# A hybrid HGRN2 and pooling block on 8 cores: moved DMA transposes and weight stores, a reordered second mixer, and the pooling map folded into the output weight

### What does this kernel compute?

```python
mod = c_act @ w_ada + b_ada                       # (B, 6D), c_act = silu(c)
sh_a, sc_a, gt_a, sh_m, sc_m, gt_m = split(mod, 6)
u = rmsnorm(h, norm_mix_w) * (1 + sc_a) + sh_a
q, f_logit, v, g, p = split(u @ w_in)             # 4 x 512 + 512 columns
o_rec = hgrn2(q, f_logit, v, g, lb, g_norm_w)
#   f = lb + (1-lb)*sigmoid(f_logit); k = 1-f; S_t = diag(f_t) S_{t-1} + k_t v_t^T (4 heads, 128x128, chunks of 32)
#   o_t = S_t^T (silu(q_t) / sqrt(128));  o_rec = rmsnorm(o) * g_norm_w * silu(g)
# pooling, group i of 4, window w = 2, 4, 8, 16:
pooled_i = (mean of the last min(t+1, w) rows of p_i) - p_i
mixed_i = pooled_i @ w_pool[i]                    # 128 x 128
o_pool = concat(mixed) * pool_scale
h = h + gt_a * (concat(o_rec, o_pool) @ w_out)
u = rmsnorm(h, norm_mlp_w) * (1 + sc_m) + sh_m
h = h + gt_m * (square(relu(u @ w_up)) @ w_down)  # 1024 -> 4096 -> 1024
out = rmsnorm(h, norm_final_w)
```

### What does the change do?

- MLP pieces are stored one tile later: even pieces in tile 1, odd ones in tile 2. So all 32 are cast from float32 in tiles 0 and 1, and 16 again in tile 2.
- Stores of eight mixer pieces in tile 0 (w_in 4 to 7, all of w_out) are held until the products of conditioning piece 9.
- The MLP ring takes its first two pieces into two spaces of hidT; the input rows of tile 1 are loaded ahead of MLP pieces 2 and 3.
- DMA transposes begin one tile later (first norm: tile 4, second norm and k: tile 3).
- The second mixer's stage A (t = 1) is given priorities that alternate with the UP products of tile 0; for every t > 0 the gates come before the heads. Tile 1's first statistics wait for tile 0's second norm.
- The pooling map and scale are multiplied into the pooling half of w_out once, in tile 0 (bank 3); `pool_g` with its product and eviction of every tile is gone, and the pooled values are evicted straight into ucT.

```diff
@@ -444,7 +444,6 @@
...
         ddv = lambda i, off, dims: cast(xn, F32, (2 + i) * TT + off, dims)
-        plv = lambda off, dims: cast(Et, BF16, off, dims)
         pbb = lambda i, off, dims: cast(pb[i], BF16, off, dims)
@@ -529,11 +528,12 @@
...
         MIX_SEQ = [("win", i) for i in (2, 0, 3, 1, 4, 5, 6, 7, 8, 9)] + [("wout", i) for i in range(4)]
+        MIX_REST = [("win", i) for i in (2, 0, 3, 1, 6, 7, 4, 5, 8, 9)] + [("wout", i) for i in range(4)]
         MLP_SEQ = [("wup", i) for i in range(16)] + [("wdn", i) for i in range(16)]
...
         casts = (xq(0) + [("c", "idn")] + ada(0, 1, 2, 3) + MIX_SEQ[:2] + [("c", "scanm")] + MIX_SEQ[2:4] + [("c", "cbt")]
-                 + MIX_SEQ[4:10] + [("c", "wpool")] + ada(4, 5) + MIX_SEQ[10:] + ada(6, 7, 8, 9) + MLP_SEQ[:4] + xq(1)
+                 + MIX_SEQ[4:10] + ada(4, 5) + MIX_SEQ[10:] + ada(6, 7, 8, 9) + MLP_SEQ[:2] + xq(1) + MLP_SEQ[2:4]
                  + ada(10, 11) + MLP_SEQ[4:20] + [("c", "wfb")] + MLP_SEQ[20:])
@@ -557,10 +557,12 @@
...
         def stage_ada(hb):
-            so = (hb % 3) * 8 if hb < 10 else (hb - 8) * 8
+            so = (hb % 3) * 8 if hb < 10 else 16
             P.dma("pool", dm(V(hidT, so * TT, [[1, 4096]]), wada_d.ap()[hb]),
...
             return so
+
+        B_late = Buf("late")
@@ -569,7 +571,8 @@
...
                              V(cact, k * 4, [[1, 4]]), k == 0, k == 7, skip_group_check=True) for k in range(8)],
-                         reads=B_hid[so:so + 8] + C("cact"), writes=[B_pb[bank]], dur=8 * 0.06)
+                         reads=B_hid[so:so + 8] + C("cact"),
+                         writes=[B_pb[bank]] + ([B_late] if hb == 9 and nn == 3 else []), dur=8 * 0.06)
             n0, n1 = hb0 * 4, hb1 * 4
@@ -606,7 +609,10 @@
...
         cload("pool", "scanm", scanm, scan_d, 262144)
-        cload("pool", "wpool", wpool, wpool_d, 262144)
+        P.dma("sp", dm(rsb[:], wpool_d.ap()), writes=[B_rsb], key="c_wpool", nbytes=262144)
+        for g in range(4):
+            P.dve(ts(V(wpool, g * 128, [[1, 128]]), V(rsb, g * 128, [[1, 128]]), V(psc, g, [[1, 1]]), None, ALU.mult),
+                  reads=[B_rsb] + C("psc"), writes=C("wpool"), dur=0.2)
         P.dve(tt(lbp[:], V(lbl, 0, [[1, 4]]), V(lbl, 4, [[1, 4]]), ALU.subtract), reads=C("lbl"), writes=C("lbp"), dur=0.2)
@@ -616,7 +622,7 @@
...
         def store_tile(kind, pc):
-            return min({"win": 0, "wout": 0}.get(kind, pc % 2), NT - 1)
+            return min({"win": 0, "wout": 0}.get(kind, 1 + pc % 2), NT - 1)
@@ -628,31 +634,52 @@
...
+        held = []
+
+        def store(kind, pc, i, after):
+            P.dma("sp", dm(scr[kind].ap()[pc], wall(i)), reads=wbufs(i) + after, writes=[B_scr[kind][pc]],
+                  key="s_%s%d" % (kind, pc), nbytes=524288)
+
+        def fold_pool(i):
+            for g in range(4):
+                bk = 3
+                P.pe([mm(pb[bk][:], V(wpool, g * 128, [[1, 128]]), W4(i, g), True, True)], reads=wbufs(i) + C("wpool"),
+                     writes=[B_pb[bk]], dur=MM)
+                if g % 2 == 0:
+                    P.act(actf(W4(i, g), pb[bk][:], AF.Copy), reads=[B_pb[bk]], writes=wbufs(i), dur=0.6)
+                else:
+                    P.dve(cp(W4(i, g), pb[bk][:]), reads=[B_pb[bk]], writes=wbufs(i), dur=0.69)
+
         class Ring:
-            def __init__(self, slots, seq, first=()):
+            def __init__(self, slots, seq, rest, first=()):
                 self.slots = slots
                 self.first = first
+                self.rest = rest
                 self.seq = seq
...
                 self.n += 1
-                assert self.seq[n % len(self.seq)] == (kind, pc), (n, kind, pc)
+                assert (self.seq if n < len(self.seq) else self.rest)[n % len(self.seq)] == (kind, pc), (n, kind, pc)
                 i = self.first[n] if n < len(self.first) else self.slots[n % len(self.slots)]
...
                           dur=0.55, boost=30.0, at=CAST_AT[(kind, pc)] if n < len(self.seq) else None)
+                    if kind == "wout" and pc % 2 == 1:
+                        fold_pool(i)
                     if n >= len(self.seq) * store_tile(kind, pc):
-                        P.dma("sp", dm(scr[kind].ap()[pc], wall(i)), reads=wbufs(i), writes=[B_scr[kind][pc]],
-                              key="s_%s%d" % (kind, pc), nbytes=524288)
+                        if (kind == "win" and 4 <= pc < 8) or kind == "wout":
+                            held.append((kind, pc, i))
+                        else:
+                            store(kind, pc, i, [])
                 else:
...
-        ring_mix = Ring([2, 3, 0, 1], MIX_SEQ, first=[0, 1, 2, 3, 4, 5, 6, 7, 8, 9, 0, 1, 2, 3])
-        ring_mlp = Ring([4, 5, 6, 7], MLP_SEQ)
+        ring_mix = Ring([2, 3, 0, 1], MIX_SEQ, MIX_REST, first=[0, 1, 2, 3, 4, 5, 6, 7, 8, 9, 0, 1, 2, 3])
+        ring_mlp = Ring([6, 7, 4, 5], MLP_SEQ, MLP_SEQ, first=[8, 9])
@@ -660,18 +687,20 @@
...
-        def stats(rows, dumps):
+        B_turn = Buf("turn")
+
+        def stats(rows, dumps, after=(), done=()):
             r = state["st"] % NST
...
                 P.act(actf(dump, src, AF.Square, accum_out=V(ss, r * 4 + j, [[1, 1]])),
-                      reads=Bs, writes=[B_ss[r]] + Bd, dur=1.25)
+                      reads=Bs + list(after), writes=[B_ss[r]] + Bd, dur=1.25)
             P.act(actf(V(rst, r * 4, [[1, nj]]), V(ss, r * 4, [[1, nj]]), AF.Ln, bias=epsc[:], scale=1.0 / D),
...
             P.act(actf(V(rst, r * 4, [[1, nj]]), V(rst, r * 4, [[1, nj]]), AF.Exp, scale=-0.5),
-                  reads=[B_rst[r]], writes=[B_rst[r]], dur=0.21, aset="B")
+                  reads=[B_rst[r]], writes=[B_rst[r]] + list(done), dur=0.21, aset="B")
             return r
@@ -687,16 +716,17 @@
...
             for h in range(2):
-                r = stats(rows[2 * h:2 * h + 2], [(V(xn, j * D, [[1, D]]), [B_xn[j]]) for j in (2 * h, 2 * h + 1)])
+                r = stats(rows[2 * h:2 * h + 2], [(V(xn, j * D, [[1, D]]), [B_xn[j]]) for j in (2 * h, 2 * h + 1)],
+                          after=[B_turn] if (t, Aname) == (1, "A1") else (), done=[B_turn] if (t, Aname, h) == (0, "A2", 1) else ())
                 for jj in range(2):
...
                           reads=rows[j][1] + [B_rst[r]], writes=[B_xn[j]], dur=0.75)
-            if t >= (3 if Aname == "A1" else 2):
+            if t >= (4 if Aname == "A1" else 3):
                 for j in range(4):
...
                                                                       in_=V(xn, j * D, [[1, D]])),
-                          reads=[B_xn[j]], writes=[B_dst[k][j] for k in range(8)], key="tp%s%d" % (Aname, j), nbytes=800000, dur=2.0, lat=1.0)
+                          reads=[B_xn[j]], writes=[B_dst[k][j] for k in range(8)], key="tp%s%d" % (Aname, j), nbytes=524288, dur=2.0, lat=0)
                 for k in range(8):
@@ -730,6 +760,13 @@
...
             P.label = "A%d" % t
+            turn = [0]
+
+            def tick(n=1.0):
+                if t == 1:
+                    P.base = 10.0 + 0.1 * turn[0]
+                    turn[0] += n
+
             def head(h):
@@ -763,10 +800,10 @@
...
                       reads=[B_pb[bs]] + C("cbt"), writes=[B_scT[h]], dur=0.69)
-                if t >= 2:
+                if t >= 3:
                     P.dma("sp", lambda e: e.dma_start_transpose(out=V(koutk, h * TT, [[128, 4], [1, 128]]),
                                                                 in_=V(koutT, x * TT, [[1, TT]])),
-                          reads=[B_koutT[x]], writes=[B_koutk[h]], key="tk%d" % h, nbytes=350000, dur=1.5, lat=3.0)
+                          reads=[B_koutT[x]], writes=[B_koutk[h]], key="tk%d" % h, nbytes=262144, dur=1.5, lat=4)
                 else:
@@ -778,6 +815,7 @@
...
                     ubs = [B_uc[k][j] for k in range(8)]
+                    tick()
                     for half in range(2):
@@ -818,11 +859,11 @@
...
             if t > 0:
+                gate(0)
+                gate(1)
                 head(0)
...
                 tokproj(4, vtok, B_v, "v")
-                gate(0)
-                gate(1)
                 head(2)
@@ -832,6 +873,7 @@
...
             tokproj(8, ptok, B_p, "p")
+            P.base = 10.0 * t
@@ -852,14 +894,8 @@
...
                 P.pe(fns, reads=rb + C("cbt"), writes=[B_pb[bp]], dur=8 * MS)
-                P.dve(cp(plv(j * 512, [[1, 512]]), pb[bp][:]), reads=[B_pb[bp]], writes=[B_E[j // 2]], dur=0.69)
-
-            def pool_g(g):
-                bx = 3 if t == 0 else 6 + g % 2
-                P.pe([mm(V(pb[bx], 0, [[128, 4], [1, 128]]), V(wpool, g * 128, [[1, 128]]), plv(g * 128, [[512, 4], [1, 128]]),
-                         True, True)], reads=B_E + C("wpool"), writes=[B_pb[bx]], dur=MM)
-                P.act(actf(V(ucT, (4 + g) * TT, [[1, TT]]), pb[bx][:], AF.Copy, scale=V(psc, g, [[1, 1]])),
-                      reads=[B_pb[bx]] + C("psc"), writes=B_uc[4 + g], dur=0.69)
```

(13 more changed lines are left out.)

### What did one profiled run look like?

The page is one execution under the profiler, slowest core; times in us unless marked ns, Lnnn a source line. Parts: engine busy times, 40 slices in busy tenths (PEclk is TensorE's granted clock), DMA queues, the critical chain, the costliest instruction groups (busy, mean ns, idle before and its releaser), DMA issues.

```text
span 2917.5 us, 47416 instructions; the slowest of 8 cores (2872.2 to 2917.5 us)
## 1 busy us (share of the span) xinstructions
PE 2754.4 (94%) x16464; PEld 1377.9 (47%) x16464; DVE 1751.3 (60%) x3405; ACT 1421.9 (49%) x2390; POOL 138.2 (5%) x264
## 2 busy tenths in 40 slices
PE   3678999899999999999999999999999999999998
PEld 2444454354544545454454545445454544545444
DVE  2556466376665757666574766657576565756642
ACT  3455354263654536365463646445274544526422
POOL 2001100000000000000000000000000000000000
PEclk7789999999999999999999999999999999999999
DMA  9989998976748567574856757476675647666454
GB/s 181 193 191 200 199 248 197 185 225 180 240 145 233 178 181 223 166 227 144 248 178 186 229 167 213 143 233 192 184 234 168 222 142 225 196 175 198 130 181 145
DMA packets 288490, 563.41 MB, mean 193 GB/s; under 512 B 161520, under 2 KB 161776, under 8 KB 286720
## 3 DMA queue, kind: packets, MB, share of 16 engines
q1 hardware_dynamic: 250960, 419.62, 48.0%
q0 software_dynamic: 37296, 140.76, 20.9%
HBM read 512.78 MB, written 57.70 MB: 196 GB/s over the span
## 4 chain that ended last, share of the span: by engine, by line
PE 83%; DMA 12%; DVE 2%; issue 1%; SPq 1%; POOL 0%; another core or an unknown queue 0%; ACT 0%; DVEq 0%; ACTq 0%; POOLq 0%
PE pb L503 83%; DMA wsl<-win_s 4%; DMA wsl<-w_in 2%; DMA xh<-x 1%; DMA wsl<-w_up 1%; DMA wsl<-w_down 1%; DMA wsl<-wdn_s 1%; DMA wdn_s<-wsl 1%; DVE pb L517 1%; DVE xh L517 1%; DMA hidT<-w_ada 1%; SPq L697 0%; DMA wsl<-wup_s 0%; DMA u2T<-xn 0%
## 5 line engine op out<-in xcount | busy, mean ns | idle before, releaser
L503 PE MATMUL pb<-u2T,wsl 128*128 128x512 bf16 x4096 | 939.9, 380 | 13.7 <-DMA wsl<-w_up 7.9
L503 PE MATMUL pb<-wsl,hidT 128*128 128x512 bf16 x4096 | 907.0, 381 | 24.1 <-DMA wsl<-w_down 13.4
L503 PEld LDWEIGHTS pb<-wsl,hidT 128*128 128x128 bf16 x4096 | 397.6, 98 | 513.0 <-issue 45.7
L503 PEld LDWEIGHTS pb<-u2T,wsl 128*128 128x128 bf16 x4096 | 390.3, 98 | 460.7 <-issue 20.3
L513 DVE TENSOR_SCALAR pb<-pb 128x512 f32<-128x512 f32 x512 | 357.0, 698 | 263.8 <-PE pb L503 260.7
L503 PE MATMUL pb<-wsl,ucT 128*128 128x256 bf16 (+1 forms) x3008 | 473.5, 313 | 12.1 <-DMA wsl<-win_s 8.2
L509 ACT ACTIVATE hidT<-pb 128x512 bf16<-128x512 f32 x512 | 305.4, 596 | 354.2 <-DVE pb L513 343.6
L503 PE MATMUL pb<-ucT,wsl 128*128 128x512 bf16 x1536 | 356.6, 386 | 34.1 <-DMA wsl<-win_s 28.8
L503 PEld LDWEIGHTS pb<-wsl,ucT 128*128 128x128 bf16 x3008 | 294.7, 99 | 179.0 <-issue 28.2
L517 DVE TENSOR_TENSOR pb<-pb,gbc 128x512 f32<-128x512 f32 x256 | 174.0, 695 | 325.6 <-PE pb L503 325.6
L520 DVE SCALAR_TENSOR_TENSOR S<-S,decs,pb 128x128 f32<-128x128 f32 x1024 | 286.0, 341 | 18.3 <-PE pb L503 7.7
(11 more groups left out here) (105 smaller groups left out, 1862.0 us busy)
## 6 DMA issues: line engine op xcount, KB each, us to landing
wsl<-wup_s SPq DMA_DIRECT2D x232, 512.0 KB, 3.9
wsl<-wdn_s SPq DMA_DIRECT2D x232, 512.0 KB, 3.9
wsl<-win_s SPq DMA_DIRECT2D x150, 512.0 KB, 5.9
xh<-x POOLq DMA_DIRECT2D x64, 512.0 KB, 7.4
wsl<-wout_s SPq DMA_DIRECT2D x60, 512.0 KB, 7.1
out<-xh POOLq DMA_DIRECT2D x60, 512.0 KB, 7.4
fg<-x POOLq DMA_DIRECT2D x28, 512.0 KB, 6.1
qs<-x POOLq DMA_DIRECT2D x28, 512.0 KB, 7.7
```

The lines of the kernel that those rows point to most:

```text
L503: return lambda e: e.matmul(out, lhsT=lhsT, rhs=rhs, start=start, stop=stop, **k)
```

### How fast was the old version?

| | |
|---|---|
| median of the runs | 2913.0 us (2907.12, 2913.0, 3033.19) |
| the profiled execution | 2919.06 us, span of its slowest core 2917.5 us |
| TensorE (PE) busy | 2754.4 us, 94% of the span |
| VectorE (DVE) / ScalarE (ACT) busy | 1751.3 us (60%) / 1421.9 us (49%) |
| granted TensorE clock, mean of the core | 0.976 |
| chain that ended last | PE 83%, DMA 12%, DVE 2% |
| SyncE DMA queue | 419.62 MB in 48.0% of the 16 engines' span |
| GpSimd DMA queue (casts are counted by the bytes written) | 140.76 MB in 20.9% of the 16 engines' span |

### What happened to the run time?

Faster: a run takes 1.3% less time than it did.

| | before | after |
|---|---|---|
| median of the runs | 2913.93 us | 2872.17 us (2867.09 to 2879.37) |
| ratio after/before | | 0.9866, 95% interval 0.9835 to 0.9898 |
| profiled execution, its slowest core | 2919.06 us, 2917.5 us | 2873.12 us, 2871.6 us |
| mean span of the eight cores in the profile | 2898 us | 2862 us |
| mean granted clock of the slowest core | 0.976 | 0.980 |

The change makes the kernel 1.3% faster. In the comparison of the medians that is 42 us, inside the forecast range. In some executions, whatever the kernel, cores 0 to 3 or 4 to 7 or all show a lower granted clock and longer spans; ratios compare executions without this, and where a profiled one has it (cores 4 to 7, in the run of the fold and the gates' order on the kernel before), cores 0 to 3 alone are used.

The account below looks back on a forecast made before the run. TensorE was taken to bound the kernel from the third tile on, transfers before that. The terms, -20 +7 -15 -5 +5 -4 = -32 us, gave about 2880 us, with 2845 to 2908 us expected 8 times in 10.

Parts of the forecast that it names:

- The bound: From the third tile on TensorE bounds the kernel, busy 391.0 of 400 us at 1100 to 1500; before that, transfers.
- the work taken from ScalarE: ScalarE and VectorE work that goes is off the path; no term in the sum.
- The fold of the pooling map into w_out: 64 pooling products go, 22.0 us busy and 4.3 us idle; eight fold products take back about 3 us: net 20 less.
- The transposes: 80 TensorE transposes added, 32 for each norm and 16 for k, at 0.09 us each: 7 us more.
- The start: Waits of 26.5 us for conditioning pieces and 25.1 us for second tile's normalised rows fall by a third: 15 us less.
- Tiles 1 and 2: 16 more casts in each, replacing cheaper loads, with the queue already near full: 5 us more.
- The two terms for the later stores: Tile 0 loses 16 MLP stores, 5 us less; tiles 1 and 2 get 16 more casts each, 5 us more.
- way to end slower: Casts overfill tiles 1 and 2, late stores hold ring slots, TensorE starves some 90 us at lowered clock: about 2975 us.
- The waits for mixer weights in later tiles: 36.9 us of waits for weights from scratch recur in most tiles; gates ahead of heads may shift some: 4 less.

### Why was the prediction right, and where its steps were not?

**The outcome and its cause.** The forecast was 2880 us (2845 to 2908); 2872 us was measured, a ratio of 0.9866. The main cause is the steady part: from tile 3 to tile 14 a tile takes 167.46 us instead of 170.45, which makes 33 of the 36 us between the two kernels at the end of tile 14. Put alone into the kernel before, the folded pooling map gave a ratio of 0.9920, and with the gates moved ahead of the heads as well 0.9896. With the gates put back behind the heads the whole change gave only 0.9947. Of the 3.0 us a tile, 1.3 are waits of TensorE (2.44 to 1.12 us) and about 1.4 the busy time of the pooling product (22.0 us in 16 tiles), of which the runs with the fold alone put in or taken out show 1.1; what little is left was not traced to one part. The later stores of the MLP pieces worked against it: with them put back into tiles 0 and 1 the time fell to a ratio of 0.9776, some 26 us faster than the change as it is.

**The bound: right from the fourth tile on.** The prediction said that TensorE bounds the kernel from the third tile on, so that only its work and its waits count. In the kernel after, the third tile is no longer bound so: the DMA share there is 0.90 and TensorE waits 20.4 us. TensorE was busy for 391.0 of 400 us at 1100 to 1500 us before, and for 394.09 after. ScalarE's busy time fell by 61 us (1421.9 to 1360.6) and VectorE's did not move (1751.3, 1752.6); that the work taken from ScalarE did not pay is argued from this bound and was not tried alone.

**The fold of the pooling map into w_out, put at 20 us net: right in size where it was tried alone.** Put alone into the kernel before, it gave 23 us less (17 to 30). Taken out of the full change it cost only 5 us more in the timed runs and 14 us by the end of tile 14; why it gives less there stays open. The fold products themselves took 3.7 us and 4.9 us of waits. One thing was not foreseen and turned out harmless. The fold scales the map on VectorE ahead of the first rows, and the scaling waits 8.4 us for the map's load: the first product of the run starts at 24.3 us instead of 15.8 on the same core. But the first products with w_in start at 44.7 us after and 44.8 us before (means of the cores), since TensorE then waits less for the conditioning pieces.

**The transposes, put at 7 us more: a little high.** The group of row transposes grew from 14.4 to 17.9 us and the one of k from 3.1 to 4.6 us, 5 us together. This part was not tried alone.

**The start, put at 15 us less for a third of two waits: the waits were misread, and the gain did not last.** The 25.1 us of waits for normalised rows were taken for the second tile's. 15.8 us of them are the very first product waiting for the first rows, and this piece grew to 24.9 us. As means of the cores, up to the end of tile 1, the wait for conditioning pieces fell from 25.1 to 14.3 us and that for rows rose from 25.6 to 28.0. With the fold undone the two were 22.4 and 22.6 us, so most of the fall is only this wait moved ahead of the first product. Together the two waits gave 8 us. Against that 12.6 us of a new wait came, for the second mixer's first weight pieces, behind the held stores of what lies in their ring slots. SyncE's timeline in the kernel after (start, time over which they are issued, count):

```profile
141.94 2.51 SPq L525 DMA_DIRECT2D win_s<-wsl  x4
144.50 2.45 SPq L525 DMA_DIRECT2D wout_s<-wsl  x4
164.68 30.79 SPq L525 DMA_DIRECT2D wsl<-win_s  x7
```

and the product that needs them:

```profile
180.63 1.01 PE L502 MATMUL pb<-ucT,wsl 128*128 128x512 bf16 x2 [14.86 <-DMA wsl<-win_s]
```

The chain of work there runs from the store of a w_out piece, which took 26.5 us to land, to the load of the second of these pieces:

```profile
145.44 26.48 DMA wout_s<-wsl
...
171.98 9.67 DMA wsl<-win_s
```

That the slot waits for its store is read from these lines and was not tried alone. Still, the end of tile 0 came 21 us earlier and that of tile 1 35 us earlier. The largest fall up to there was in waits that the prediction did not list, those for the casts of w_up and w_down: from 18.7 to 2.6 us, and to 7.3 us with the MLP stores put back. All waits together fell by 22 us, and the mean granted clock rose from 0.88 to 0.91 in tile 0 and from 0.97 to 0.99 in tile 1. With the MLP stores put back into tiles 0 and 1 these gains were 7 and 23 us, so 14 and 12 us of them were the stores that had gone; with the fold alone tile 1 ended 12 us earlier and tile 0 no earlier. How much each of the held stores, the ring and the alternating priorities gave was not taken apart.

**Tiles 1 and 2, put at 5 us more for the extra casts: the direction was right, this is the term that was mis-sized.** The two terms for the later stores were 5 us less in tile 0 and 5 us more in tiles 1 and 2, nothing in sum. Measured, with the stores put back, were 14 us less in tile 0 and 28 us more in tile 2, and 18 to 26 us more in all. Tile 1 hardly changed (180.6 us, and 178 with the stores put back). Tile 2 grew from 164 to 200 us: waits rose from 2.3 to 20.4 us, the DMA share from 0.66 to 0.90, and the mean granted clock fell from 1.00 to 0.95. The granted clock has two levels, 1.2 and 2.4 GHz, so a mean of 0.95 says that TensorE spent about a tenth of tile 2 at 1.2 GHz. It did so after its waits. Two windows of core 6 (columns as above):

```profile
685.00:690.00 5.00, 1.17 (x7) 0.33 (x5) 0.00 (x0) 0.71 (x1) 0.00 (x0) 0.99 1.19 141
690.00:695.00 5.00, 2.33 (x6) 0.59 (x4) 0.00 (x0) 0.73 (x3) 0.00 (x0) 0.50 1.28 103
```

The Trainium skill ("TensorE: Matmul & The Clock Gate", Part 1) calls the throttled clock the default state that activity releases; the trace agrees, with 0.80 in 25 us with 14.86 us busy and 1.00 in the same 25 us with 24.76 us busy, once the casts were gone.

With the stores put back tile 2 shrank by 28 us (200 to 172 us). The waits are 19.5 us of this. The slow clock accounts for the rest by an estimate: a tenth of 200 us at half speed costs 10 us. Meanwhile the end of tile 14 came 18 us earlier and the timed runs were 26 us faster. The prediction's way to end slower, TensorE starved in tiles 1 and 2 at a lowered clock for some 90 us, came about in kind, but only in tile 2 and with 28 us.

The prediction knew that the queue was near full and still gave a few microseconds. What it left out is what the late stores and casts do to the transfers beside them. In tile 2 of one core a cast took 9.3 us to land, but the plain load of w_down took 7.6 us where it took 4.6 with the stores put back, and the transposes of the second norm 16.7 where they took 6.4. And each late store stands in SyncE's list and waits there for its cast to land, with the mixer's loads behind it. The Trainium skill ("DMA: Bandwidth & Descriptors", Anatomy of one DMA) says that DMA engines do not wait on semaphores and that any such wait happens on the issuing sequencer. The trace agrees: SyncE, which issues these stores, waited 54.6 us for landings of casts in that tile, and not at all with the stores put back. How the 28 us divide between this and the full DMA engines was not taken apart.

**The waits for mixer weights in later tiles, put at 4 us less: right in direction, too small.** The waits for w_in pieces from scratch fell from 1.89 to 0.61 us a tile, about 14 us in eleven tiles. The gates' order is the cause: on core 2 the wait was 25.5 us with the fold alone and 9.1 us with the gates moved too, 3.7 us after the change and 20.0 us with the gates moved back. Where it waited before, the two timelines show. TensorE before (start, us, count, wait):

```profile
1274.92 3.66 PE L503 MATMUL pb<-wsl,ucT 128*128 128x256 bf16 x32
1278.41 1.03 PE L503 MATMUL pb<-u2T,wsl 128*128 128x512 bf16 x4
1279.28 1.91 PE L503 MATMUL pb<-wsl,ucT 128*128 128x256 bf16 x16
1282.73 1.89 PE L503 MATMUL pb<-ucT,wsl 128*128 128x512 bf16 x8 [1.54 <-DMA wsl<-win_s]
```

and SyncE at that time:

```profile
1269.12 6.36 SPq L526 DMA_DIRECT2D wsl<-win_s  x2
1279.52 0.32 SPq L526 DMA_DIRECT2D wsl<-wup_s  x1
1285.56 0.32 SPq L526 DMA_DIRECT2D wsl<-win_s  x1
```

The gate's product (512 columns, from ucT) came in the midst of the value projection (256 columns), and the loads of all those pieces crowd through four slots. After the change the rest of the forget, query and gate products run in one row, with four loads issued beside them (TensorE's line, then SyncE's):

```profile
1252.66 10.52 PE L502 MATMUL pb<-ucT,wsl 128*128 128x512 bf16 x47
```

```profile
1250.31 13.27 SPq L525 DMA_DIRECT2D wsl<-win_s  x4
```

That the crowding of the slots is the reason is read from these lines; the runs show only that the order is.

**Why the total came out right.** Misses of opposite sign met: the later stores cost 18 to 26 us where their two terms came to nothing, and against that the later waits gave about 10 us more than forecast (14 against 4). The other parts of the start, with the fold, were worth 15 us by the end of tile 2: so far ahead of the kernel before is the kernel with the MLP stores put back. The range held; the sum is no evidence that each term was right.

### What carries over to other kernels?

Price an extra cast from float32 in the very stretch where it falls, and not by its own transfer alone. Look at what its traffic does to the loads beside it (4.6 to 7.6 us to landing here), and at what stands behind its store in the list that waits for it. Then add the slow clock that follows TensorE's waits. Follow a gain at the start to the end of the next tiles before counting it: here 35 us were won in two tiles and lost in the third. Where every engine has a fixed list, look at what a small new operation stands ahead of, but follow the delay to the next step that waits for something else: a 0.3 us scaling that waits for its load held the first product back by 8.5 us, and 20 us later nothing of that was left.

### What was not expected of the hardware?

Over the same 25 us of tile 2 on core 6, with the DMA engines full in both, the traced rate is 172 GB/s with the late stores and 272 GB/s with the stores put back. Most of such a gap can be a matter of counting, since the GpSimd queue counts a cast by the bytes that it writes. Over the whole of tile 2 the traced rate divided by the busy share is 239 GB/s with the late stores and 288 GB/s without. Counting the 14 casts of that stretch by the bytes that they read makes the first 280 GB/s, an estimate. So over the tile the DMA engines moved about as much for each busy microsecond in both kernels, and the busy share, not GB/s, shows how full they are.
